# Gate and up products of two feed-forward blocks in Strassen's block form, the down product in 11 rounds

## The chip, the cores and the metric

The kernel runs on one core of a Trainium2 chip. The metric is device time in microseconds (us) for one execution. The engines are named as in the profile: PE is the matrix engine, PEld its weight loads, DVE the vector engine, ACT the scalar engine, POOL GpSimd, and SP issues the DMAs.

## The reference, cut to what matters

Two layers over 1088 tokens (1024 of a new stream, 64 of a running one), model width 1024, hidden width 2816, float32. Each layer has an input projection, two mixers, an output projection and a feed-forward block; the change touches the feed-forward block alone.

```python
def rmsnorm(x, g):
    xf = x.astype(jnp.float32)
    y = xf * lax.rsqrt(jnp.mean(xf * xf, axis=-1, keepdims=True) + RMS_EPS)
    return (y * g.astype(jnp.float32)).astype(x.dtype)

def swiglu(h, wg, wu, wd):
    return (jax.nn.silu(h @ wg) * (h @ wu)) @ wd
...
        x = x + swiglu(rmsnorm(x, norm_ffn_g[i]), ffn_w_gate[i], ffn_w_up[i], ffn_w_down[i])
```

## The kernel before

All activations lie feature-major: a tile is 128 features by tokens, and the 1088 tokens are split into three groups of 384, 384 and 320 columns (GROUPS, numbered 0, 1, 2). Every product is computed in two parts for accuracy: an operand is split into a rounded "hi" and a remainder "lo", and PE adds three matmuls per 128-deep k-step, hi x hi, hi x lo and lo x hi (lines 332 to 334).

All projections run as a list of stages (lines 292 to 298), each a row of output tiles of 128 features. For one output tile, SP loads the raw weights (L408), ACT rounds them to w_hi (L426), POOL subtracts to w_lo (L460), and pe_tile (L319) runs over the three groups, for each over all k-steps, into one PSUM bank per group. Weights and PSUM banks have two slots, so that tile n+1 runs while tile n is taken out of PSUM and tile n+2 is loaded. A feed-forward block takes the 22 hidden tiles in groups of 4, 6, 6 and 6 (FFN_GROUPS): for each group a stage of gate and up tiles in turn, 8 k-steps each, and then a stage of the 8 output tiles of the down product with 4 or 6 k-steps. Each group of a gate or up tile is scaled with rstd by DVE (L580); ACT applies Silu (L696), DVE multiplies (L716), ACT rounds to hid_hi (L730), POOL subtracts to hid_lo (L740). The down stage waits group by group for hid_lo and DVE adds its result to x (L752).

At the turn from the output projection into the block, DVE adds the last output tile to x group by group, ACT makes h_hi of all eight tiles of that group (L496), DVE h_lo (L504). POOL forms the sum of squares (L521, L524) during the output projection, one matmul with ones per group adds it over the partitions (L387), DVE (L562) and ACT (L570, L573) make rstd from it while PE already runs the second gate tile. At the end of the block of layer 0 the next stage's h_hi and h_lo are made tile by tile behind the last down stage, with three h_lo per output tile on DVE. Every engine takes its instructions in the order of the code; a wait on a semaphore holds all that is behind it on that engine.

## Time and profile before

| what | us |
|---|---|
| runs of the kernel (3) | 2963.70, 2969.49, 2971.42; median 2969.49 |
| the profiled execution | 2966.96 |
| its span, first to last instruction | 2965.2 |
| feed-forward block of layer 0, about | 855.8 to 1646.5 |
| feed-forward block of layer 1, about | 2152.8 to 2946 |

The profile is of one execution. Its page gives each engine's busy time as a share of the span and the span in 40 equal slices; other views give groups of instructions by line with count, busy time, mean duration and idle time before them, and single instructions in order of time. In rows of a timeline the first two numbers are start and duration in us; the times of a group row are "busy us, mean ns | idle us before it". Matmuls overlap, so the pace of PE is read from start to start and not from the durations.

### The profile page before, as it was taken

The numbers are of one execution on the slowest core, as the hardware profiler recorded it, in microseconds if no ns is written. First come the engines' busy times: TensorE is split into PE (matmuls) and PEld (weight loads), VectorE is DVE, ScalarE is ACT, GpSimd is POOL, SyncE is SP. The second block draws the span as 40 slices with busy tenths as digits, with TensorE's granted clock in tenths as the row PEclk, the third lists the DMA queues.
The fourth block names the chain that finished last, engine by engine and source line by source line (L and its number), as shares of the span: only waits on it lengthen the run. The fifth ranks groups of instructions, "written<-read, shape, count | busy, mean of one in ns | idle before, by whom it ended". The sixth has DMA issues, their size and how long they took to land.

```text
span 2965.2 us, 58310 instructions
## 1 busy us (share of the span) xinstructions
PE 2786.7 (94%) x24001; PEld 2642.1 (89%) x24001; DVE 1166.6 (39%) x2252; ACT 753.0 (25%) x1449; POOL 829.7 (28%) x628
## 2 busy tenths in 40 slices
PE   7997887789899999999999999898999999999997
PEld 6997765565899999999999999766999999999997
DVE  5137676655342221121123599964132221121123
ACT  4003334327232121121122211355131120211210
POOL 2121000001443232232236422221632332332345
PEclk9998999999999999999999999999999999999999
DMA  6594000000211111111111211202111111111112
GB/s 154 60 63 45 4 3 2 3 7 18 98 41 36 57 43 38 49 47 38 50 41 45 111 42 51 89 1 75 50 36 43 50 37 48 48 38 50 43 41 76
DMA packets 54147, 138.67 MB, mean 47 GB/s; under 512 B 7392, under 2 KB 23392, under 8 KB 53728
## 3 DMA queue, kind: packets, MB, share of 16 engines
q1 hardware_dynamic: 53984, 136.31, 18.3%
q8 instruction: 124, 2.03, 0.3%
q14 instruction: 39, 0.32, 0.0%
...
## 4 chain that ended last, share of the span: by engine, by line
PE 79%; issue 8%; DVE 7%; ACT 4%; POOL 1%; SPq 1%; DMA 1%; POOLq 0%; DVEq 0%; ACTq 0%
PE PS L332 22%; PE PS L334 22%; PE PS L333 22%; PE PS L1094 1%; PE PS L1497 1%; DVE h_lo L504 1%; PE PS L987 1%; POOL w_lo L460 1%; PE PS L1564 1%; PE PS L1538 1%; SPq L1834 1%; PE PS L1106 1%; DVE xx L1425 1%; PE PS L1058 1%; DMA w_raw<-in_w_oe 1%
## 5 line engine op out<-in xcount | busy, mean ns | idle before, releaser
L332 PE MATMUL PS<-h_hi,w_hi 128*128 128x384 f32 (+1 forms) x3456 | 1133.9, 328 | 37.4 <-DVE h_lo L504 26.0
L333 PE MATMUL PS<-h_lo,w_hi 128*128 128x384 f32 (+1 forms) x3456 | 1131.6, 327 | 0.0
L334 PE MATMUL PS<-h_hi,w_lo 128*128 128x384 f32 (+1 forms) x3456 | 1131.4, 327 | 0.0
L460 POOL TENSOR_TENSOR w_lo<-w_raw,w_hi 128x1024 fp32r<-128x1024 f32 (+2 forms) x208 | 473.9, 2278 | 1081.7 <-ACT w_hi L426 1081.7
L332 PEld LDWEIGHTS PS<-h_hi,w_hi 128*128 128x128 f32 x3456 | 651.6, 189 | 39.8 <-issue 38.0
L333 PEld LDWEIGHTS PS<-h_lo,w_hi 128*128 128x128 f32 x3456 | 651.6, 189 | 0.3
L334 PEld LDWEIGHTS PS<-h_hi,w_lo 128*128 128x128 f32 x3456 | 651.6, 189 | 0.0
L426 ACT ACTIVATE w_hi<-w_raw 128x1024 fp32r<-128x1024 f32 (+2 forms) x208 | 201.9, 971 | 892.0 <-PE PS L334 855.5
L334 PE MATMUL PS<-hid_hi,w_lo 128*128 128x384 f32 (+1 forms) x1056 | 346.9, 328 | 0.0
L332 PE MATMUL PS<-hid_hi,w_hi 128*128 128x384 f32 (+1 forms) x1056 | 346.7, 328 | 0.0
L333 PE MATMUL PS<-hid_lo,w_hi 128*128 128x384 f32 (+1 forms) x1056 | 346.6, 328 | 0.0
L752 DVE TENSOR_TENSOR x<-PS,x 128x384 f32 (+2 forms) x240 | 128.3, 535 | 544.3 <-PE PS L334 538.9
L580 DVE TENSOR_TENSOR gate_t<-PS,rstd 128x384 f32<-128x384 f32 x144 | 76.2, 534 | 410.8 <-PE PS L334 407.4
L580 DVE TENSOR_TENSOR up_t<-PS,rstd 128x384 f32<-128x384 f32 x144 | 77.1, 535 | 385.4 <-PE PS L334 385.4
L740 POOL TENSOR_TENSOR hid_lo<-hid_t,hid_hi 128x384 f32 (+1 forms) x132 | 127.8, 968 | 321.0 <-ACT hid_hi L730 321.0
L333 PEld LDWEIGHTS PS<-hid_lo,w_hi 128*128 128x128 f32 x1056 | 198.3, 188 | 0.0
L334 PEld LDWEIGHTS PS<-hid_hi,w_lo 128*128 128x128 f32 x1056 | 198.3, 188 | 0.0
L332 PEld LDWEIGHTS PS<-hid_hi,w_hi 128*128 128x128 f32 x1056 | 198.2, 188 | 0.0
L1744 DVE SCALAR_TENSOR_TENSOR zc<-u_buf,conv_par,zc 128x1118 f32<-128x1118 f32 x116 | 192.6, 1660 | 3.1
L730 ACT ACTIVATE hid_hi<-hid_t 128x384 f32 (+1 forms) x132 | 67.0, 507 | 439.5 <-DVE hid_t L716 439.5
L696 ACT ACTIVATE gate_t<-gate_t 128x384 f32<-128x384 f32 x132 | 66.5, 507 | 366.0 <-DVE gate_t L580 366.0
L521 POOL TENSOR_TENSOR gate_t<-x 128x384 f32 (+3 forms) x96 | 78.4, 817 | 115.2 <-DVE x L752 114.8
...
## 6 DMA issues: line engine op xcount, KB each, us to landing
w_raw<-in_w_gu SPq DMA_DIRECT2D x88, 512.0 KB, 3.4
...
w_raw<-in_w_e SPq DMA_DIRECT2D x20, 512.0 KB, 5.9
w_raw<-in_w_o SPq DMA_DIRECT2D x20, 512.0 KB, 3.5
...
x_home<-x SPq DMA_DIRECT2D x1, 4352.0 KB, 13.2
w_raw<-in_w_oe SPq DMA_DIRECT2D x8, 512.0 KB, 6.4
...
```

Of the source, the lines that this page charges most:

```text
L332: pe.matmul(out, w_h, a_h, start=k == 0, stop=False)
L333: pe.matmul(out, w_h, a_l, start=False, stop=False)
L334: last = pe.matmul(out, w_l, a_h, start=False, stop=k == kn - 1)
L426: act.activation(w_hi[slot][:, 0:kn, :], w_raw[slot][:, 0:kn, :], ACT.Copy).then_inc(sm["w_hi_ready"], 1)
L460: pool.tensor_tensor(w_lo[slot][:, 0:kn, :], w_raw[slot][:, 0:kn, :], w_hi[slot][:, 0:kn, :].bitcast(F32), ALU.subtract).then_inc(sm["w_lo ...
L521: pool.tensor_tensor(sq_t[:, g, 0:cn], x[:, ds(i, 1), c0:c0 + cn], x[:, ds(i, 1), c0:c0 + cn], ALU.mult).then_inc(sm["sq_done"], 1)
L580: ins = dve.tensor_tensor(out, PS[:, NG * slot + g, 0:cn], rstd[:, c0:c0 + cn], ALU.mult)
L696: act.activation(gate_t[:, g, 0:cn], gate_t[:, g, 0:cn], func).then_inc(sm["gate_ready"], 1)
L730: act.activation(hid_hi[:, ds(j, 1), c0:c0 + cn], hid_t[:, g % 2, 0:cn], ACT.Copy)\
L740: pool.tensor_tensor(hid_lo[:, ds(j, 1), c0:c0 + cn], hid_t[:, g % 2, 0:cn], hid_hi[:, ds(j, 1), c0:c0 + cn].bitcast(F32), ALU.subtract).t ...
L752: dve.tensor_tensor(x[:, ds(i, 1), c0:c0 + cn], PS[:, NG * slot + g, 0:cn], x[:, ds(i, 1), c0:c0 + cn], ALU.add).then_inc(sm["evac_done"], 1)
L1744: ins = dve.scalar_tensor_tensor(zc[:, :], u_buf[:, m, t:t + ZW], weight, zc[:, :], ALU.mult, ALU.add)
```

## The change

Only the two feed-forward blocks change, and what leads into and out of them.

**Gate and up.** A pair is one gate tile and one up tile of the same 128 hidden features. Its weights are cut into a low and a high half of the k-steps: gate low and high (A11, A12), up low and high (A21, A22), four k-steps each. The tokens of groups 0 and 1 are the two columns of Strassen's scheme in Winograd's form: seven block products P1 to P7 of four k-steps and 384 columns instead of eight. The sums that it needs of the weights are S1 = up low + up high, S2 = S1 - gate low, S3 = gate low - up low, S4 = gate high - S2 (dve_weight_sums, four DVE operations of 128x512 per pair). The sums over tokens are formed once per layer at the turn (t_hi and t_lo, three tiles of four k-steps, and t4, which takes the place of low k-steps of group 1 in h). Group 2 stays a plain product in four blocks, E1, E2 (gate) and F1, F2 (up). The eight half-tiles A11, A12, S2, S3, S1, A21, S4, A22 are "operands": each is rounded by ACT and subtracted by POOL as 128x512 into one of four half buffers, i % 4 (act_operand, pool_operand). The partial results go through five PSUM banks; ACT copies three of them out midway (first_copy), DVE adds and scales.

**Down.** After each two pairs (HID = 2) one round of the down product adds two k-steps for all 8 output tiles to x: 11 rounds per layer instead of 4 stages, 24 additions on DVE per round, four PSUM banks in turn, groups in the order 1, 2, 0. Its weights are four operands per round.

**Buffers, turn and ends.** Raw weights have three buffers instead of two (sp_ffn). All loops of the block are written out. At the turn DVE and ACT also make the token sums and split h by groups 0, 2, 1 (BLOCK_LIST). At the end the squares are made by ACT and summed by POOL (act_last_down, pool_ffn), and the next stage of layer 0 waits for all 24 parts of h_lo (h_complete). The diff, cut to what the text speaks of (a line of the form dve.wait_ge is a wait on a semaphore):

```diff
-HID = 6
-FFN_GROUPS = [(0, FT % HID)] + [(k, HID) for k in range(FT % HID, FT, HID)]
+HID = 2
+ROUNDS = FT // HID
+OP_END = (2, 4, 5, 6, 7, 8, 9, 11)
+A11, A12, S2, S3, S1, A21, S4, A22 = range(PAIR_OPS)
+P1, E1, P2, E2, P6, P7, P5, F1, P3, F2, P4 = range(1, 12)
+G0_SUM, G2_DONE, G0_DONE, U1_SUM, G1_DONE, U1_DONE, U2_DONE, U0_SUM, U0_DONE = range(1, 10)
+DOWN_BANKS = (5, 6, 7, BANK_B)
+DOWN_ORDER = (1, 2, 0)
...
+BLOCK_LIST = ([("h", k, 0) for k in range(KT)] + [("h", k, 2) for k in range(KT)]
+              + [("h", k, 1) for k in range(KH, KT)] + [("t4", k, 1) for k in range(KH)])
...
+def pe_block(pe, bank, parts, hi, lo, cn, first, last):
+    w_h, w_l = parts
+    out = PS[:, bank, 0:cn]
+    for k in range(KH):
+        pe.matmul(out, w_h[:, k, :], hi[:, k, :], start=first and k == 0, stop=False, skip_group_check=True)
+        pe.matmul(out, w_h[:, k, :], lo[:, k, :], start=False, stop=False, skip_group_check=True)
+        ins = pe.matmul(out, w_l[:, k, :], hi[:, k, :], start=False, stop=last and k == KH - 1,
+                        skip_group_check=True)
+    ins.then_inc(sm["pair_product"], 1)
...
+def pe_pair(pe, layer, p):
...
+    parts = pe_operand(pe, b + A11)
+    if p == 0:
+        pe.wait_ge(sm["evac_done"], bases[S_IN[layer] + 2] * NG - 1)
+    evacuated(G1_DONE)
+    blocks_ready(KH)
+    h_block(BANK_A, parts, low, 0)
+    if p == 0:
+        pe.wait_ge(sm["evac_done"], bases[S_IN[layer] + 2] * NG)
+    evacuated(G2_DONE)
+    blocks_ready(KT + KH)
+    h_block(BANK_E, parts, low, 2, last=False)
+    parts = pe_operand(pe, b + A12)
+    evacuated(G0_SUM)
+    if p and p % HID == 0:
+        pe.wait_ge(sm["down_added"], (layer * ROUNDS + p // HID) * KT * NG)
+    blocks_ready(KT)
+    h_block(BANK_B, parts, high, 0)
+    blocks_ready(2 * KT)
+    h_block(BANK_E, parts, high, 2, first=False)
+    if p == 0:
+        pe_stats(pe, 1 + 2 * layer)
+    parts = pe_operand(pe, b + S2)
+    pe.wait_ge(sm["first_copy"], 3 * q + 1)
+    tokens_ready(1)
+    t_block(BANK_A, parts, 1, False)
+    parts = pe_operand(pe, b + S3)
+    evacuated(U0_SUM)
+    tokens_ready(2)
+    t_block(BANK_D, parts, 2, True)
+    parts = pe_operand(pe, b + S1)
+    pe.wait_ge(sm["first_copy"], 3 * q + 2)
+    tokens_ready(3)
+    t_block(BANK_A, parts, 0, False)
+    parts = pe_operand(pe, b + A21)
+    evacuated(U2_DONE)
+    h_block(BANK_F, parts, low, 2, last=False)
+    parts = pe_operand(pe, b + S4)
+    pe.wait_ge(sm["first_copy"], 3 * q + 3)
+    blocks_ready(2 * KT + KH)
+    h_block(BANK_A, parts, high, 1, first=False)
+    parts = pe_operand(pe, b + A22)
+    h_block(BANK_F, parts, high, 2, first=False)
+    pe.wait_ge(sm["pair_evac"], 9 * q + U1_SUM)
+    blocks_ready(N_BLOCKS)
+    h_block(BANK_D, parts, low, 1, first=False)
...
+def pe_down(pe, layer, r):
+    n = layer * ROUNDS + r
+    q = layer * FT + HID * r + HID - 1
+    def products(i, v, g, kk, parts):
+        w_h, w_l = parts
+        m = v // NG % 2
+        out = PS[:, DOWN_BANKS[v % 4], 0:GROUPS[g][1]]
+        hi, lo = hidden_hi_part(kk, g), hidden_lo_part(kk, g)
+        if v < NG:
+            pe.wait_ge(sm["hid_lo_ready"], NG * (q - 1 + kk) + DOWN_ORDER.index(g) + 1)
+        pe.matmul(out, w_h[:, HID * m + kk, :], hi, start=kk == 0, stop=False)
+        pe.matmul(out, w_h[:, HID * m + kk, :], lo, start=False, stop=False)
+        return pe.matmul(out, w_l[:, HID * m + kk, :], hi, start=False, stop=kk == HID - 1)
+    def bank_free(v):
+        if r == 0 and v == 0:
+            pe.wait_ge(sm["stat_read"], (2 + 2 * layer) * NG)
+        if v == 3:
+            pe.wait_ge(sm["pair_evac"], 9 * q + G0_SUM)
+        if v >= 4 or (n and v != 3):
+            pe.wait_ge(sm["down_added"], n * KT * NG + v - 3)
+    for u in range(DOWN_OPS):
+        i = down_op(layer, r) + u
+        parts = pe_operand(pe, i)
+        for m in range(2):
+            events = [(6 * u + NG * m + e, g) for e, g in enumerate(DOWN_ORDER)]
+            if u == 0 and m == 0:
+                for v, g in events:
+                    bank_free(v)
+                    products(i, v, g, 0, parts)
+                for v, g in events:
+                    products(i, v, g, 1, parts).then_inc(sm["down_product"], 1)
+                continue
+            for v, g in events:
+                bank_free(v)
+                products(i, v, g, 0, parts)
+                products(i, v, g, 1, parts).then_inc(sm["down_product"], 1)
...
+def act_operand(act, i):
...
+        old_r, old = divmod(n - 4, ROUND_OPS)
+        if old < HID * PAIR_OPS:
+            q = layer * FT + HID * old_r + old // PAIR_OPS
+            act.wait_ge(sm["pair_product"], 11 * q + OP_END[old % PAIR_OPS])
+        else:
+            act.wait_ge(sm["down_product"], (layer * ROUNDS + old_r) * KT * NG + 6 * (old - HID * PAIR_OPS + 1))
...
+    act.activation(operand_parts(i)[0], operand_source(i), ACT.Copy).then_inc(sm["operand_hi"], 1)
...
+def act_out(act, layer):
...
+    act_scaled(act, layer, KH - 1)
+    act_blocks(act, layer, 0, KT)
+    act_tokens(act, layer, KH - 1)
+    act_blocks(act, layer, KT, 2 * KT)
+    act_first_copy(act, layer, 0)
+    act_operand(act, layer * LAYER_OPS + 2)
+    act_operand(act, layer * LAYER_OPS + 3)
+    act_blocks(act, layer, 2 * KT, N_BLOCKS)
...
+def act_pair(act, layer, p):
+    q = layer * FT + p
+    b = pair_op(layer, p)
+    def up_copy(g, event):
+        act.wait_ge(sm["pair_product"], 11 * q + event)
+        if q:
+            act.wait_ge(sm["hid_lo_ready"], NG * (q - 1) + DOWN_ORDER.index(g) + 1)
+        act.activation(up_part(g), PS[:, BANK_A, 0:384], ACT.Copy).then_inc(sm["first_copy"], 1)
+    def silu(g, step):
+        act.wait_ge(sm["pair_evac"], 9 * q + step)
+        act.activation(gate_part(g), gate_part(g), ACT.Silu).then_inc(sm["silu_done"], 1)
+    if p:
+        act_first_copy(act, layer, p)
+    act_operand(act, b + 4)
+    act_operand(act, b + 5)
+    up_copy(0, P6)
+    act_operand(act, b + 6)
+    if p == 0:
+        act_rstd(act, 1 + 2 * layer)
+    silu(0, G0_DONE)
+    silu(2, G2_DONE)
+    act_operand(act, b + 7)
+    up_copy(1, P5)
+    act_operand(act, b + 8)
+    act_operand(act, b + 9)
+    silu(1, G1_DONE)
+    act_operand(act, b + 10)
+    for n, g in enumerate(DOWN_ORDER):
+        act.wait_ge(sm["hid_ready"], NG * q + n + 1)
+        if layer * ROUNDS + p // HID:
+            act.wait_ge(sm["down_product"], (layer * ROUNDS + p // HID) * KT * NG)
+        act.activation(hidden_hi_part(p % HID, g), up_part(g), ACT.Copy).then_inc(sm["hid_hi_ready"], 1)
+    act_operand(act, b + 11)
...
+def act_last_down(act, layer):
...
+            to = sq_t[:, g, 0:GROUPS[g][1]] if i else sumsq[:, token_cols(g)]
+            act.activation(to, x[:, i, token_cols(g)], ACT.Square).then_inc(sm["square_done"], 1)
+            if layer == 0:
+                act_h(act, norm, 2, [(i, g)])
...
+def pool_pair(pool, layer, p):
+    q = layer * FT + p
+    b = pair_op(layer, p)
+    for i in range(b + 4, b + 11):
+        pool_operand(pool, i)
+    for n, g in enumerate(DOWN_ORDER):
+        pool.wait_ge(sm["hid_hi_ready"], NG * q + n + 1)
+        pool.tensor_tensor(hidden_lo_part(p % HID, g), up_part(g), hidden_hi_part(p % HID, g).bitcast(F32),
+                           ALU.subtract).then_inc(sm["hid_lo_ready"], 1)
+    pool_operand(pool, b + 11)
...
+def dve_weight_sums(dve, layer, p, parts=(S1, S2, S3, S4)):
...
+            ins = dve.tensor_tensor(s1, up[:, low, :], up[:, high, :], ALU.add)
+            ins = dve.tensor_tensor(s2, s1, gate[:, low, :], ALU.subtract)
+            ins = dve.tensor_tensor(gate[:, low, :], gate[:, low, :], up[:, low, :], ALU.subtract)
+            ins = dve.tensor_tensor(gate[:, high, :], gate[:, high, :], s2, ALU.subtract)
...
+def dve_out(dve, layer):
...
+    residual(KT - 1, 0)
+    dve_block_lo(dve, layer, 0, KT)
+    residual(KT - 1, 1)
+    dve_token_sums(dve, layer, KH - 1)
+    residual(KT - 1, 2)
+    dve_block_lo(dve, layer, KT, 2 * KT)
+    dve_weight_sums(dve, layer, 0, (S1, S2))
+    dve_token_lo(dve, layer, KH - 1, TOKEN_ORDER[:1])
+    dve_weight_sums(dve, layer, 0, (S3, S4))
+    dve_token_lo(dve, layer, KH - 1, TOKEN_ORDER[1:])
+    dve_block_lo(dve, layer, 2 * KT, 2 * KT + KH)
+    dve_rstd(dve, 1 + 2 * layer)
+    dve_block_lo(dve, layer, 2 * KT + KH, N_BLOCKS)
+    dve.wait_ge(sm["rstd_ready"], (2 + 2 * layer) * NG)
...
+def dve_pair(dve, layer, p):
...
+    product(P2)
+    dve.wait_ge(sm["first_copy"], 3 * q + 1)
+    dve.tensor_tensor(gate_part(0), PS[:, BANK_B, 0:384], gate_part(0), ALU.add).then_inc(sm["pair_evac"], 1)
+    product(E2)
+    scaled(gate_part(2), PS[:, BANK_E, 0:320], 2)
+    evacuated(G0_SUM)
+    scaled(gate_part(0), gate_part(0), 0)
+    product(P7)
+    dve.wait_ge(sm["first_copy"], 3 * q + 3)
+    dve.tensor_tensor(up_part(1), PS[:, BANK_D, 0:384], up_part(1), ALU.add).then_inc(sm["pair_evac"], 1)
+    product(P3)
+    scaled(gate_part(1), PS[:, BANK_A, 0:384], 1)
+    evacuated(U1_SUM)
+    scaled(up_part(1), up_part(1), 1)
+    if p % HID < HID - 1:
+        dve_weight_sums(dve, layer, p + 1)
+    product(F2)
+    if q:
+        dve.wait_ge(sm["hid_lo_ready"], NG * (q - 1) + DOWN_ORDER.index(2) + 1)
+    scaled(up_part(2), PS[:, BANK_F, 0:320], 2)
+    product(P4)
+    dve.wait_ge(sm["first_copy"], 3 * q + 2)
+    dve.tensor_tensor(up_part(0), PS[:, BANK_D, 0:384], up_part(0), ALU.add).then_inc(sm["pair_evac"], 1)
+    hidden(0, 1, U1_DONE, 3)
+    evacuated(U0_SUM)
+    scaled(up_part(0), up_part(0), 0)
+    hidden(1, 2, U2_DONE, 2)
+    hidden(2, 0, U0_DONE, 1)
...
+def dve_down(dve, layer, r):
+    n = layer * ROUNDS + r
+    last = r == ROUNDS - 1
+    for i in range(KT):
+        for g in DOWN_ORDER:
+            v = down_event(i, g) - 1
+            dve.wait_ge(sm["down_product"], n * KT * NG + v + 1)
+            dve.tensor_tensor(x[:, i, token_cols(g)], PS[:, DOWN_BANKS[v % 4], 0:GROUPS[g][1]],
+                              x[:, i, token_cols(g)], ALU.add).then_inc(sm["down_added"], 1)
+        if last and layer == 0 and i:
+            dve_h(dve, 2, 2, [(i - 1, g) for g in DOWN_ORDER], 2 * KT * NG + (i - 1) * NG)
+        if not last and i == KT // 2:
+            dve_weight_sums(dve, layer, HID * (r + 1))
+    if last and layer == 0:
+        dve_h(dve, 2, 2, [(KT - 1, g) for g in DOWN_ORDER], 2 * KT * NG + (KT - 1) * NG)
...
+    pe_stage(pe, S_IN[1], h_hi, h_lo, h_complete(pe, 2), norm=2)
```

## Rows read from the trace of the kernel before

**Rows 1.** Page: granted PE clock in 40 slices, tenths of full speed.
```profile
PEclk9998999999999999999999999999999999999999
```

**Rows 2.** Windows, block of layer 0: length, busy PE, PEld, DVE, ACT, POOL; clock.
```profile
868.00:1660.00 792.00, 790.43 (x4783) 789.10 (x4784) 179.91 (x322) 155.26 (x242) 270.89 (x191) 1.00 0.15 49
```

**Rows 3.** Timeline of PE, gate and up tiles: start, duration, line, operands, shape.
```profile
952.77 0.34 PE L332 MATMUL PS<-h_hi,w_hi 128*128 128x384 f32 x1
...
953.29 0.31 PE L332 MATMUL PS<-h_hi,w_hi 128*128 128x320 f32 x1
...
956.37 0.31 PE L332 MATMUL PS<-h_hi,w_hi 128*128 128x320 f32 x1
...
956.81 0.33 PE L332 MATMUL PS<-hid_hi,w_hi 128*128 128x384 f32 x1
```

**Rows 4.** Timeline of PE, a down tile: first and sixth of six matmuls.
```profile
1200.93 0.34 PE L334 MATMUL PS<-hid_hi,w_lo 128*128 128x384 f32 x1
...
1201.81 0.34 PE L333 MATMUL PS<-hid_lo,w_hi 128*128 128x384 f32 x1
```

**Rows 5.** Timeline of PE at the turn, in brackets idle before and releaser.
```profile
860.84 0.42 PE L332 MATMUL PS<-h_hi,w_hi 128*128 128x384 f32 x1 [0.73 <-DVE h_lo L504]
...
868.17 0.39 PE L332 MATMUL PS<-h_hi,w_hi 128*128 128x320 f32 x1 [2.92 <-DVE h_lo L504]
```

**Rows 6.** Timeline of PE, first matmul after the block of layer 0.
```profile
1647.78 0.41 PE L332 MATMUL PS<-h_hi,w_hi 128*128 128x384 f32 x1 [1.31 <-DVE h_lo L504]
```

**Rows 7.** Timeline of DVE, ACT and POOL around a hidden tile.
```profile
957.00 0.49 DVE L580 TENSOR_TENSOR up_t<-PS,rstd 128x320 f32<-128x320 f32 x1 [2.21 <-PE PS L334]
...
958.21 0.47 ACT L730 ACTIVATE hid_hi<-hid_t 128x320 fp32r<-128x320 f32 x1 [2.86 <-DVE hid_t L716]
...
958.76 0.88 POOL L740 TENSOR_TENSOR hid_lo<-hid_t,hid_hi 128x320 fp32r<-128x320 f32 x1 [2.32 <-ACT hid_hi L730]
...
876.35 1.42 DVE L580 TENSOR_TENSOR gate_t<-PS,rstd 128x384 f32<-128x384 f32 x3 [1.73 <-ACT rstd L573]
878.29 0.56 DVE L580 TENSOR_TENSOR up_t<-PS,rstd 128x384 f32<-128x384 f32 x1 [0.52 <-PE PS L334]
878.88 0.56 DVE L716 TENSOR_TENSOR hid_t<-up_t,gate_t 128x384 f32<-128x384 f32 x1
```

**Rows 8.** Groups by line and shape: busy us, mean ns | idle before.
```profile
L716 DVE TENSOR_TENSOR hid_t<-up_t,gate_t 128x384 f32<-128x384 f32 x88 | 49.4, 562 | 16.5 <-DVE up_t L580 15.9
L1339 DVE TENSOR_TENSOR sa<-PS,sa_mask 128x768 f32<-128x768 f32 x36 | 34.0, 955 | 25.9 <-PE PS L1066 25.5
L730 ACT ACTIVATE hid_hi<-hid_t 128x384 f32 x72 | 37.8, 525 | 254.0 <-DVE hid_t L716 254.0
L426 ACT ACTIVATE w_hi<-w_raw 128x512 fp32r<-128x512 f32 x16 | 10.1, 628 | 61.0 <-PE PS L334 61.0
L740 POOL TENSOR_TENSOR hid_lo<-hid_t,hid_hi 128x384 f32 x72 | 72.8, 1011 | 172.7 <-ACT hid_hi L730 172.7
L460 POOL TENSOR_TENSOR w_lo<-w_raw,w_hi 128x512 fp32r<-128x512 f32 x16 | 20.7, 1293 | 68.9 <-ACT w_hi L426 68.9
```

**Rows 9.** DVE beside POOL: timeline at the turn, group of the last down stage.
```profile
855.05 3.00 DVE L504 SCALAR_TENSOR_TENSOR h_lo<-x,gains,h_hi 128x384 fp32r<-128x384 f32 x3
...
857.97 2.19 DVE L504 SCALAR_TENSOR_TENSOR h_lo<-x,gains,h_hi 128x384 fp32r<-128x384 f32 x4
...
855.20 1.13 POOL L521 TENSOR_TENSOR gate_t<-x 128x384 f32<-128x384 f32 x1 [4.14 <-DVE x L752]
...
L504 DVE SCALAR_TENSOR_TENSOR h_lo<-x,gains,h_hi x24 | 21.5, 948 | 0.0
```

**Rows 10.** Page, DMA issues: KB each, median us from issue to landing.
```profile
w_raw<-in_w_gu SPq DMA_DIRECT2D x88, 512.0 KB, 3.4
```

**Rows 11.** Timeline of ACT at the turn: Exp, table load.
```profile
875.03 1.29 ACT L573 ACTIVATE rstd<-rstd 128x384 f32<-128x384 f32 x3
876.33 1.28 ACT L696 ACT_TABLE_LOAD   x1
```

495 lines of the change are left out of this document (335 added, 160 removed).

## The prediction

> **What bounds the kernel now.** I read the page's clock line first, then the table of windows, then PE's own rows in time. The granted clock is 1.00 in the block [rows 2], its upper level (2.4 GHz), and under nine tenths in no slice of the span but the fourth [rows 1]. Inside a block PE is busy 790.4 of 792 us, while DVE has 180, ACT 155 and POOL 271 us [rows 2]: the block is PE-bound, and every matmul taken out of it counts in full as long as nobody else is made to end last. One 384-column matmul costs 0.1735 us from start to start, one of 320 columns 0.1466 us [rows 3]. PE's waits are at the turn (0.73 and 2.92 us) [rows 5] and 1.31 us at the end [rows 6]; from the up tiles into a down tile it goes without one, the first hid matmul starting at the usual 0.147 [rows 3].
>
> **The matmuls: -91.6 us.** A pair (one gate and one up tile) now takes 48 k-steps of 3 groups, 96 matmuls of 384 columns and 48 of 320. After, groups 0 and 1 take seven blocks of 12 instead of eight, group 2 its four blocks as before: 84 and 48. So 12 matmuls of 384 go per pair; 2 layers x 22 pairs x 12 = 528, times 0.1735 = 91.6 us [rows 3]. A pair falls from 23.7 to 21.6 us. The down product keeps its number of matmuls (48 of each group per round, 23.7 us), but comes in 11 rounds of two pairs, not in 4 groups.
>
> **The round change: +61.6 us, the largest cost.** Before, the hidden tile of a stage's last pair was finished group by group while PE still worked on the next group, and PE never waited there. Now the last block of a pair, P4, belongs to all that is left: dve_pair does the sum of up group 0, hidden of group 1, scale, hidden of 2, hidden of 0, in that order and all behind the wait for P4; ACT rounds each, POOL subtracts each, and PE needs all three low parts for the second k-step of the first down tile. Zero at the end of P4: DVE starts at 0.2 after the next matmul's start, as at 956.81 and 957.00 [rows 3, 7], its next operation follows after 0.47 (three in 1.42), so hidden of group 1 is ready at 0.2 + 0.47 + 0.56 = 1.23; ACT 0.03 + 0.525 gives 1.8; POOL 0.08 + 1.01 gives 2.9; PE 3.0 [rows 7, 8]. Until then it has nine matmuls of the first k-step, 1.5 us. POOL then goes 0.88 and 1.01 us apart, so PE ends the three tiles at 5.6 instead of 2.96: **2.6 us** per round. A POOL operation that meets a DVE one with two SBUF operands makes one of them wait [rows 9], which shifts the third part, to 2.95 in all. I take 2.8; ends 2.3 and 3.4. 22 rounds: 61.6 (51 to 75).
>
> **Inside the pairs: 0.** Per operand ACT needs 0.63 and POOL 1.29 us [rows 8], 0.7 + 1.3 = 2 us from a free buffer to a ready operand, and a buffer of four comes free at least three blocks (5.5 us) before it is needed. POOL has 8 x 1.29 + 3 x 0.97 = 13.2 of 21.6 us. The tightest covers are two ACT copies: up group 0 is copied after P6 (ends at 9.7, copied by 10.5) and P5 overwrites at 11.8; the copy after P5 (13.9, copied by 14.6) is needed at 15.6. So 1.0 to 1.3 us of F1 and P7 hide them. DVE's weight sums in the even pair (4 x 0.69, between the rows of 384 and 768 elements, 0.56 and 0.96 [rows 8]) put off the tail of that pair by 0.8 us; the next who wants it is the copy before P6, with 2 us left. Loads land in 3.4 us [rows 10]; the tightest, the up tile of the odd pair, is released at 12.6 and wanted at 18.6. If this cover is gone, half a microsecond per pair costs 22 us.
>
> **Weight sums in the down product: +2.** After the fifth tile DVE has four sums before its next addition, 4 x 0.69 with overlap 2.5 us. PE may run four banks ahead, 4 x 0.99 us, and its bank comes free about when it wants it. Ends 0 and 0.5 us in each of 20 rounds; I take 0.1.
>
> **The down matmuls' pitch: -2.6.** With hid as the moving operand a 384-column matmul takes 0.176 us, not 0.1735 [rows 3, 4], for a reason that I do not see in the trace; the hidden tiles lie elsewhere after. Kept: 0. Gone: 2112 x 0.0025 = 5.3. I take the middle.
>
> **The turn into the block: +13.** Statistics cost PE the same as before. Before it waits 3.65 us [rows 5]. After, three things queue on DVE behind the residual of group 0: eight low parts of group 0, the residual of group 1, four chained token sums (0.6 each), the residual of group 2, low parts of group 2. E1 needs that last residual and four of those low parts, 5.4 to 9 us after the out product's end, and P1 covers only 2.1: 3 to 5 us. Later ACT has in one queue eight splits (4 us), three operands, the copy, a table load (1.28), Ln and Exp (1.29 for Exp, Ln a little longer) and a second table load [rows 11], two Silus, one operand, and only then the copy that P3 waits for; Silu itself waits for DVE's scaling with rstd. That is ready 4 to 5 us after PE wants it; before, the second PSUM set covered this. With 0.4 to 2 at S1, 8.7 to 12.1 us instead of 3.65: +6.5 per layer, 13 in all (9 to 20).
>
> **The ends: +11 and +1.** In the last round of layer 0 DVE also makes the next stage's low parts: per tile three additions (1.42) and three dve_h of about 0.9 (mean 0.948 in the same place before, with POOL at work [rows 9]), 4.1 us against PE's 2.97. It ends at 39 us where PE ends at 26.4, and the next stage now waits for all 24 parts: 12.5 less the 1.31 that it waited before, +11 (5 to 14). In layer 1 the last addition goes through ACT's square and POOL's sum as it went through POOL's two operations: +1.
>
> **Sum.** -91.6 + 61.6 + 2 - 2.6 + 13 + 11 + 1 = -5.6 us. The profiled execution took 2966.96 us (span 2965.2), so 2961.4; it lies 2.5 us under the median of the runs, 2969.49, and inside them. I give **2962**. What can be told from no change is about 0.3%, 8.9 us, so the forecast itself is "no difference that can be measured", with a lean to faster.
>
> **Rivals.** (1) *DVE and POOL shut each other out: slower, 2990.* Nearly all new DVE work reads two SBUF operands (six operations a pair, eight weight sums a round) and POOL works more densely than before. In the turn of before, three DVE operations took 3.00 us beside POOL, and the next four 2.19 us without it [rows 9]. The Trainium skill, "SBUF — State Buffer", section "Who interferes with whom", says that such a DVE instruction contends with a POOL one that reads SBUF, and that the pair of ports is an exclusive lock held for the whole instruction. As far as that row goes, the trace agrees with it. Place and price, from the rows: a round change of 3.4 instead of 2.8 (+13), the sums late by 0.4 (+8), the last round at 4.6 us per tile (+3.5), turns 4 us longer (+8): +27 us, 2988 to 2994. It decides from 3.5 us per round change on. Against it: at the moment of the chain only hidden of groups 2 and 0 meet POOL. (2) *The low ends: faster, 2940.* The chain at 2.3 (50.6), the slower pitch gone (-5.3), no wait at the sums, turns +10, end +8, +1: -27. For it: code without loops has gaps of 0.03 us between dependent operations [rows 7], 878.29 and 878.88. (3) *The copies come late: slower, 2983.* If ACT is held by an operand that waits for PE in front of the copy of P5, the 1.0 us of cover is gone; half a microsecond in each of 44 pairs is +22. Against it: every wait ahead of the copy ends 2 us earlier. That the change does not do what it says can hardly be: the matmuls are counted in the code and PE has no idle time that could absorb the saving.
>
> **How the numbers follow.** Forecast (-16 to +6) 0.45; rival 2 0.26; rival 1 0.19; rival 3 0.10. A third of the forecast's case lies beyond -8.9 us. Faster by over 0.3%: 0.26 + 0.14 = 0.40; slower: 0.19 + 0.07 = 0.26; within: 0.34. The range takes in the price of rivals 1 and 2, 2938 to 2990.
>
> **What would show it.** Right: PE idle some 2.8 us in each of 22 places, in front of a down matmul, released by POOL's hid_lo; about 528 fewer matmuls at an unchanged pitch; a wait for DVE's h_lo at the end of layer 0 of over 10 us; a wait for an ACT copy in the first pair of each layer. Wrong: waits spread over all 44 pairs (rival 3), hid_lo or the DVE operations well above 1.01 and 0.56 us (rival 1), or waits under 2.3 us per round (rival 2). A lower granted clock in the block would break the whole sum; nothing in the rows speaks for it, since it stays at 1.00 through the waits of the turn [rows 1, 5].

## The result and the profile after

The changed kernel takes 3001.95 us (median of four runs, 2996.80 to 3004.38) where the kernel before, run beside it, takes 2970.45: a ratio of 1.0094, with a 95% interval of 1.0063 to 1.0124. By the ratio it is slower by about 28 us. The prediction was 2962 us with a range of 2938 to 2990: too low by 40 us, on the wrong side of no change, and outside its range. The profiled executions are 29.8 us apart (2996.80 and 2966.96; spans 2995.0 and 2965.2), and the ledger below is made for these.

Page of the changed kernel: busy time of each engine with its share and instructions, then the granted PE clock in 40 slices.

```profile
PE 2742.8 (92%) x23473; PEld 2574.2 (86%) x23473; DVE 1583.3 (53%) x2952; ACT 963.2 (32%) x1953; POOL 1030.9 (34%) x860
...
PEclk9999999989999999999999999899999999999998
```

The matmuls went as promised: 23473, where the page of the kernel before has x24001, exactly 528 fewer. The clock line hardly differs from that of before [rows 1], because a slice of 75 us hides what happens in 3 us. Windows laid on single places of the trace show it. Columns as in [rows 2]: PE, PEld, DVE, ACT and POOL busy, then the granted clock.

```profile
856.20:859.60 3.40, 3.40 (x11) 2.93 (x10) 3.35 (x5) 1.43 (x4) 1.43 (x2) 0.50 0.00 0
863.00:866.40 3.40, 3.40 (x13) 3.40 (x14) 3.30 (x8) 0.95 (x3) 0.00 (x0) 0.50 0.00 0
886.90:890.30 3.40, 3.40 (x13) 3.40 (x13) 1.21 (x3) 0.53 (x1) 1.71 (x2) 0.50 0.50 154
...
920.00:923.40 3.40, 3.35 (x20) 3.35 (x21) 1.92 (x4) 0.00 (x0) 1.05 (x1) 1.00 0.33 92
990.20:992.40 2.20, 2.20 (x8) 2.20 (x8) 0.56 (x1) 0.00 (x0) 0.50 (x1) 0.50 0.27 47
1061.20:1063.40 2.20, 2.20 (x9) 2.20 (x8) 0.56 (x1) 0.00 (x0) 0.53 (x1) 0.50 0.33 54
...
890.50:1655.00 764.50, 736.44 (x4369) 724.63 (x4368) 349.36 (x619) 232.42 (x442) 352.18 (x292) 0.98 0.14 44
...
1658.30:1671.90 13.60, 4.74 (x15) 4.77 (x16) 8.72 (x10) 4.99 (x8) 7.06 (x5) 0.50 0.86 332
```

The first three rows are the turn, the next three are the first three round changes, then the rest of the layer-0 block, and last the passage to the next stage. A granted clock of 0.50 is the lower of the two levels, 1.2 GHz. Before, the whole block was at 1.00 [rows 2]; after, the clock is at half for 3.4 us three times at each turn, after 7 of the 11 round changes of each layer (the second and third here, not the first), and for 13.6 us behind layer 0 (1658.30 to 1671.90, the last row). What PE did before each fall is in its rows. Here are two round changes of layer 0, the first without a fall, the second with one. Columns: start, duration, line, operands, shape, and in brackets the idle time and its releaser.

```profile
915.75 0.31 PE L900 MATMUL PS<-hid_hi,w_lo 128*128 128x320 f32 x1
...
916.24 0.33 PE L900 MATMUL PS<-hid_hi,w_lo 128*128 128x384 f32 x1
917.94 0.45 PE L898 MATMUL PS<-hid_hi,w_hi 128*128 128x384 f32 x1 [1.37 <-POOL hid_lo L1105]
...
919.09 0.41 PE L898 MATMUL PS<-hid_hi,w_hi 128*128 128x320 f32 x1 [0.34 <-POOL hid_lo L1105]
...
920.05 0.44 PE L898 MATMUL PS<-hid_hi,w_hi 128*128 128x384 f32 x1 [0.27 <-POOL hid_lo L1105]
...
920.67 0.34 PE L898 MATMUL PS<-hid_hi,w_hi 128*128 128x384 f32 x1
...
987.60 0.45 PE L898 MATMUL PS<-hid_hi,w_hi 128*128 128x384 f32 x1 [1.37 <-POOL hid_lo L1105]
...
988.75 0.41 PE L898 MATMUL PS<-hid_hi,w_hi 128*128 128x320 f32 x1 [0.35 <-POOL hid_lo L1105]
...
989.71 0.69 PE L898 MATMUL PS<-hid_hi,w_hi 128*128 128x384 f32 x1 [0.22 <-POOL hid_lo L1105]
...
990.51 0.52 PE L900 MATMUL PS<-hid_hi,w_lo 128*128 128x384 f32 x1
990.83 0.52 PE L898 MATMUL PS<-hid_hi,w_hi 128*128 128x384 f32 x1
```

From the last product of the first k-step (916.24) to the first product behind the second (920.67) PE takes 4.43 us for ten matmuls (seven of 384 columns, three of 320) that need 1.65 at the pitches of [rows 3]: the round change costs **2.78 us**. In the second one the pitch after it is 0.32 us instead of 0.1735: that is the half clock, for some ten matmuls. The waits of the two are alike to 0.05 us, yet only one is followed by a fall; what else decides, these rows don't show.

The turn of layer 0 and the end of its block, PE's rows with a wait:

```profile
855.78 0.42 PE L802 MATMUL PS<-h_hi,w_hi 128*128 128x384 f32 x1 [2.92 <-DVE x L1207]
862.87 0.50 PE L802 MATMUL PS<-h_hi,w_hi 128*128 128x320 f32 x1 [3.23 <-DVE h_lo L1197]
874.57 0.78 PE L405 MATMUL PS<-sumsq,ones 128*128 128x320 f32 x2 [3.04 <-DVE rstd L574]
885.79 0.41 PE L802 MATMUL PS<-h_hi,w_hi 128*128 128x384 f32 x1 [2.45 <-ACT up_t L1030]
...
1639.38 0.41 PE L898 MATMUL PS<-hid_hi,w_hi 128*128 128x320 f32 x1 [1.68 <-DVE x L1285]
...
1667.16 0.66 PE L348 MATMUL PS<-h_hi,w_hi 128*128 128x384 f32 x1 [10.90 <-DVE h_lo L516]
```

PE is idle for 11.6 us in four places of this turn (11.8 in that of layer 1), where before it was 3.65 in two [rows 5]. In the last round of layer 0 PE waits for DVE's additions (this row and three like it, 6.7 us in all), and then 10.9 us for the last low part, against 1.31 [rows 6].

**The ledger.** Starts of PE's last out product, last down product and so on cut both spans into stretches (before: 855.64, 1646.16, 2152.67, 2943.19; after: 852.55, 1655.93, 2176.71, 2972.38). The block of layer 0 grew by 12.9 us, that of layer 1 by 5.2, the passage from layer 0 to the end of layer 1's out product by 14.3 (11.8 of it up to the next statistics), the rest by -3.1 and +0.6: 29.9 in all. For the turn the table takes what PE's rows there need beyond the pitches of [rows 3], from start to start, less the same before: 12.7 us in each layer, of which 8.7 lie at the waits and 4.0 in matmuls at the slower pitch.

| term | predicted | measured |
|---|---|---|
| 528 matmuls | -91.6 | -91.6, same pitch |
| waits in 22 round changes | +61.6 | +61.2 (22 x 2.78) |
| half clock after round changes | 0 | +19 (by fill_round, below) |
| turns: waits | +13 | +17.4 (2 x 8.7) |
| turns: half clock | 0 | +8 (2 x 4.0; fill_both, below, gets back only 3 to 4 of it) |
| last round of layer 0 and behind it | +11 | +19.2 (7.4 of delay in the round, 11.8 behind) |
| weight sums in the down product | +2 | 0, no wait seen |
| pitch of the down matmuls | -2.6 | -5.3 (gone: 0.174 from 931.47 to 932.34) |
| end of layer 1, and stretches outside the blocks | +1 | 0 |
| sum | -5.6 | +28, of 29.9 |

### The profile page after: what moved, and what is told of

Its sections match the earlier page's. It is cut to its first block, busy times and chain, and to the rows that moved or that the text cites. A ratio compares the mean times of both kernels' runs of the same rounds, so it can differ in the third digit from the quotient of the medians.

```text
span 2995.0 us, 56511 instructions
## 1 busy us (share of the span) xinstructions
PE 2742.8 (92%) x23473; PEld 2574.2 (86%) x23473; DVE 1583.3 (53%) x2952; ACT 963.2 (32%) x1953; POOL 1030.9 (34%) x860
## 4 chain that ended last, share of the span: by engine, by line
PE 72%; DVE 9%; issue 8%; ACT 4%; POOL 4%; SPq 1%; DMA 1%; POOLq 0%; DVEq 0%; ACTq 0%
PE PS L802 10%; PE PS L804 10%; PE PS L803 10%; PE PS L898 5%; PE PS L899 5%; PE PS L900 5%; PE PS L348 4%; PE PS L350 4%; PE PS L349 4%; POOL hid_lo L1105 2%; PE PS L2029 2%; PE PS L1626 2%; SPq L2366 1%; PE PS L1519 1%; PE PS L2096 1%
## 5 line engine op out<-in xcount | busy, mean ns | idle before, releaser
L1095 POOL TENSOR_TENSOR w_lo<-w_raw,w_hi 128x512 fp32r<-128x512 f32 x352 | 435.6, 1238 | 525.1 <-ACT w_hi L955 523.2
L348 PE MATMUL PS<-h_hi,w_hi 128*128 128x384 f32 (+1 forms) x1344 | 444.2, 331 | 40.0 <-DVE h_lo L516 28.2
L802 PE MATMUL PS<-h_hi,w_hi 128*128 128x384 f32 (+1 forms) x1408 | 457.5, 325 | 17.4 <-DVE h_lo L1197 9.6
L804 PE MATMUL PS<-h_hi,w_lo 128*128 128x384 f32 (+1 forms) x1408 | 457.0, 325 | 0.0
L803 PE MATMUL PS<-h_lo,w_hi 128*128 128x384 f32 (+1 forms) x1408 | 456.9, 325 | 0.0
L349 PE MATMUL PS<-h_lo,w_hi 128*128 128x384 f32 (+1 forms) x1344 | 442.8, 329 | 0.0
L350 PE MATMUL PS<-h_hi,w_lo 128*128 128x384 f32 (+1 forms) x1344 | 442.6, 329 | 0.0
L1285 DVE TENSOR_TENSOR x<-PS,x 128x384 f32<-128x384 f32 x528 | 274.5, 534 | 211.3 <-PE PS L900 211.3
L955 ACT ACTIVATE w_hi<-w_raw 128x512 fp32r<-128x512 f32 x352 | 220.3, 627 | 488.2 <-PE PS L900 321.2
L348 PEld LDWEIGHTS PS<-h_hi,w_hi 128*128 128x128 f32 x1344 | 255.7, 190 | 41.2 <-issue 39.5
L464 POOL TENSOR_TENSOR w_lo<-w_raw,w_hi 128x1024 fp32r<-128x1024 f32 x56 | 151.7, 2708 | 399.8 <-ACT w_hi L440 399.8
L802 PEld LDWEIGHTS PS<-h_hi,w_hi 128*128 128x128 f32 x1408 | 267.2, 190 | 19.3 <-issue 13.9
L804 PEld LDWEIGHTS PS<-h_hi,w_lo 128*128 128x128 f32 x1408 | 267.6, 190 | 0.0
L803 PEld LDWEIGHTS PS<-h_lo,w_hi 128*128 128x128 f32 x1408 | 267.5, 190 | 0.0
L349 PEld LDWEIGHTS PS<-h_lo,w_hi 128*128 128x128 f32 x1344 | 255.6, 190 | 0.2
L350 PEld LDWEIGHTS PS<-h_hi,w_lo 128*128 128x128 f32 x1344 | 255.5, 190 | 0.0
```

The source lines that it names most:

```text
L348: pe.matmul(out, w_h, a_h, start=k == 0, stop=False)
L349: pe.matmul(out, w_h, a_l, start=False, stop=False)
L350: last = pe.matmul(out, w_l, a_h, start=False, stop=k == kn - 1)
L802: pe.matmul(out, w_h[:, k, :], hi[:, k, :], start=first and k == 0, stop=False, skip_group_check=True)
L803: pe.matmul(out, w_h[:, k, :], lo[:, k, :], start=False, stop=False, skip_group_check=True)
L804: ins = pe.matmul(out, w_l[:, k, :], hi[:, k, :], start=False, stop=last and k == KH - 1, skip_group_check=True)
```

## The experiments

All were timed beside the kernel before, three rounds each; the ratio is to that kernel, and the changed kernel's is 1.0094.

**1. Is it PE's standing still that the clock follows?** Throw-away matmuls in the waits of the round change, FILL = (8, 3, 2) of them:

```
+                        bank_free(3)
                         for v, g in events:
+                            for _ in range(FILL[v]):
+                                pe.matmul(PS[:, DOWN_BANKS[3], 0:384], parts[0][:, 0, :], hidden_hi_part(0, 1),
+                                          start=True, stop=True)
                             products(i, v, g, 1, parts).then_inc(sm["down_product"], 1)
```

> The changed kernel with 13 throw-away matmuls (384 columns, into a PSUM bank that is free just then) in each round change: 8, 3 and 2 of them ahead of the three products of the second k-step, where PE waits 1.53, 0.53 and 0.40 us. They take 13 x 0.1735 = 2.26 of the 2.46 us, so the wait is not longer and the work not less; only PE does not stand still. Theory (the half-clock windows after 7 of 11 round changes per layer come from PE's standing still there): the 14 windows go, 1.6 us each, so 22 us: 2997 - 22 = 2975, and the granted clock is 1.00 between the turn and the end of a layer. Rival (the clock falls because DVE, ACT, POOL and PE together do more in this block): the windows stay and the time is 2997 or a few us more.

Measured: 2983.07 us, ratio 1.0028 (1.0011 to 1.0044), some 20 us under the changed kernel where 22 were expected. Its profile, from the turn to the last round of layer 0 (columns as above):

```profile
890.00:1640.00 750.00, 746.54 (x4504) 737.29 (x4502) 343.83 (x611) 229.25 (x435) 349.61 (x291) 1.00 0.15 46
```

The clock is at 1.00, DVE, ACT and POOL as busy as before, and all 14 falls at round changes are gone. The blocks of the two layers are shorter by 9.0 and 10.0 us: 1.4 us for each fall, a little under the 1.6 expected. The rival, that the clock falls with the load of all engines, is out: the load rose. 286 additional matmuls made the kernel faster.

**2. Take the wait itself away.** The last block is no longer that of the group with the longest chain, and what can be multiplied beforehand is:

```
-            h_block(BANK_F, parts, high, 2, first=False)
             pe.wait_ge(sm["pair_evac"], 9 * q + U1_SUM)
             blocks_ready(N_BLOCKS)
             h_block(BANK_D, parts, low, 1, first=False)
+            h_block(BANK_F, parts, high, 2, first=False)
...
+            scaled(gate_part(0), gate_part(0), 0)
...
+            scaled(gate_part(2), gate_part(2), 2)
             product(P3)
...
+            hidden(1, U1_DONE)
...
+            product(P4)
+            dve.wait_ge(sm["first_copy"], 3 * q + 2)
+            dve.tensor_tensor(up_part(0), PS[:, BANK_D, 0:384], up_part(0), ALU.add).then_inc(sm["pair_evac"], 1)
+            hidden(0, U0_SUM)
             product(F2)
...
-            scaled(up_part(2), PS[:, BANK_F, 0:320], 2)
-            product(P4)
...
-            hidden(0, 1, U1_DONE, 3)
-            evacuated(U0_SUM)
-            scaled(up_part(0), up_part(0), 0)
-            hidden(1, 2, U2_DONE, 2)
-            hidden(2, 0, U0_DONE, 1)
+            hidden(2, M2_DONE)
```

The order of the down groups becomes 1, 0, 2 with it, and hidden of group 2 reads its product out of PSUM.

> The changed kernel with a shorter chain behind a pair's last block and nothing left out: P4 goes ahead of F2, the hidden tile of group 1 is multiplied before the wait for P4, and the activated gates of groups 0 and 2 are multiplied with rstd beforehand, so that behind P4 there is one sum and one product and behind F2 one product. Worked out as in the prediction, all three low parts are ready when PE wants them. Theory: the 2.46 us in 22 round changes go (43 to 54 us) and with them the 14 half-clock windows (22 us): 2997 - 70 = 2927 (2918 to 2940), granted clock 1.00 from the turn to the end of the layer. Rival 1 (the clock falls with the load of the engines): 2947, and windows stay. Rival 2 (DVE and POOL shut each other out, which sets the length of the chain): more than half of the wait stays, 2965 or more.

Measured: 2919.32 us, ratio 0.9824 (0.9795 to 0.9854): some 80 us under the changed kernel where 70 were expected (inside the range of 2918 to 2940), and faster than the kernel before. In the trace no round change waits, and the clock is at 1.00 again:

```profile
890.00:1618.00 728.00, 719.92 (x4384) 718.36 (x4385) 362.82 (x621) 232.43 (x446) 367.63 (x295) 1.00 0.15 47
```

The two blocks are shorter by 42.0 and 41.1 us. That is 11 x 2.78 = 30.6 of waits and 9 to 10 of half clock in each, as the ledger has them; in layer 0 the turn is 1.6 us shorter besides. Rival 2 (DVE and POOL set the chain's length) falls: DVE's work on two SBUF operands has not become less, and nothing waits.

**3. Put the wait back, in two sizes.** From here on the order is that of short_chain. POOL makes the first low part two times more (held_chain) or three times more (held_longer), with the same values each time, so that it is done later; the diff is that of the first:

```
+                if p % HID == HID - 1 and n == 0:
+                    for again in range(2):
+                        pool.tensor_tensor(hidden_lo_part(1, g), up_part(g), hidden_hi_part(1, g).bitcast(F32),
+                                           ALU.subtract).then_inc(sm["held"], 1)
+                        pool.wait_ge(sm["held"], 2 * (layer * ROUNDS + p // HID) + again + 1)
                 pool.tensor_tensor(hidden_lo_part(p % HID, g), up_part(g), hidden_hi_part(p % HID, g).bitcast(F32),
```

> The shortened chain (short_chain, 2919 us) with POOL making the low part of group 1 three times instead of once in each round change, the same values each time, so that only the time at which the low parts come is put off by two POOL operations. By short_chain's rows the low parts are then ready at 988.1, 989.1 and 990.0 where PE wants them at 987.05, 987.6 and 988.1: waits of 1.05, 0.5 and 0.4 us, 2.0 us per round change, 44 us in all. Theory (a wait of this kind is what lets the clock fall): half-clock windows come back after more than half of the round changes, 14 or more times 1.6 us, 22 us: 2919 + 66 = 2985. Rival (the windows had to do with the order of blocks or with what DVE and ACT did there, not with the wait): no windows, 2919 + 44 = 2963.

Measured: 2968.06 us, ratio 0.9973 (0.9962 to 0.9984). The delay per round change came out as meant, 2.06 us from start to start, but the clock fell after only **one** of the 22. The time is near that of the rival (2963) and far from that of the theory (2985): so the theory as stated failed here. Either the falls need something else that the new order had removed, or the wait was too short. So the same again with one more operation:

> As held_chain, but POOL makes the low part of group 1 four times in each round change, so PE's wait there grows from the 2.06 us measured in held_chain (half clock after 1 of 22 round changes) to 3.1 us, above the 2.63 us of the changed kernel (14 of 22). Theory (the clock falls after such a wait, the more surely the longer it is): half-clock windows after at least 14 of 22 round changes, 1.6 us each: 2968 + 22 x 1.05 + 22 to 35 = 3013 to 3026. Rival (the windows of the changed kernel came from its order of blocks): 0 to 2 windows, 2968 + 23 = 2991.

Measured: 3017.53 us, ratio 1.0146 (1.0117 to 1.0174), within the theory's 3013 to 3026 and far from the rival's 2991. The longest wait of one round change in held_chain and of one in held_longer, and two windows behind such waits of held_longer:

```profile
997.33 0.44 PE L899 MATMUL PS<-hid_hi,w_hi 128*128 128x384 f32 x1 [1.04 <-POOL hid_lo L1111]
...
996.18 0.45 PE L899 MATMUL PS<-hid_hi,w_hi 128*128 128x384 f32 x1 [2.12 <-POOL hid_lo L1111]
```

```profile
928.00:931.00 3.00, 3.00 (x18) 3.00 (x19) 1.77 (x4) 0.00 (x0) 0.94 (x1) 1.00 0.30 66
997.00:1000.00 3.00, 2.89 (x10) 2.86 (x10) 1.61 (x3) 0.00 (x0) 1.96 (x3) 0.50 0.07 7
```

Half clock follows 19 of 22 round changes. The 49 us over held_chain are 22 x 1.1 of longer waits (3.14 for 2.06 us) and 18 more falls at 1.4. So the falls come back under the new order of the blocks: it is not the order that they need. Over the four kernels the delay per round change and the falls behind 22 of them go together: none and 0 (short_chain), 2.06 us and 1, 2.78 us and 14 (the changed kernel), 3.14 us and 19. The longest single idle time grows with it (1.04, 1.37 and 2.12 us), so these runs don't tell which of the two counts.

**4. The turn.** First, the wait that the prediction had not listed, for the third statistics product:

```
+            dve_rstd(dve, 1 + 2 * layer)
             dve_block_lo(dve, layer, 2 * KT, 2 * KT + KH)
-            dve_rstd(dve, 1 + 2 * layer)
```

> The changed kernel with DVE's three rstd operations ahead of the four low parts of group 1 instead of behind them, so that the third statistics matmul of the turn doesn't wait 3.52 us for its bank. Theory: 2.5 us less in each of two turns, and one of the three half-clock windows of a turn may go with it (1.6 us): 5 to 8 us, 2989 to 2992. Rival (the low parts of group 1 are then late for P3, or Ln and Exp on ACT end the turn anyway): what is saved there comes back at the wait before P6 or P3, within 2 us of 2997.

Measured: 2997.86 us, ratio 1.0089 (1.0056 to 1.0122): the 2989 to 2992 expected were missed, and from the time alone it can't be told from the changed kernel. In the trace the wait of 3.04 us is gone at both turns and the blocks are 1.7 and 1.8 us shorter; three half-clock stretches per turn stay, and there are 16 falls after round changes instead of 14, which takes back 1.4 us per layer. Then the waits of the turn filled as in experiment 1, on top of fill_round (DVE's order is again that of the changed kernel):

```
             parts = pe_operand(pe, b + A11)
+            busy(BANK_D, 17, False)
...
+            busy(BANK_D, 20)
             pe.wait_ge(sm["evac_done"], bases[S_IN[layer] + 2] * NG)
...
-                pe_stats(pe, 1 + 2 * layer)
+                pe_stats(pe, 1 + 2 * layer, lambda: busy(BANK_D, 18))
...
+            busy(DOWN_BANKS[0], 15)
             parts = pe_operand(pe, b + S4)
```

> fill_round (2983 us) with throw-away matmuls in the turn's waits too: 17 ahead of P1, 20 ahead of E1, 18 ahead of the third statistics matmul, 15 ahead of P3, each just shorter than PE's wait there, into banks that are free. Theory 1 (the three half-clock windows of a turn cost 1.6 us each): no window at the turn, 2 x 3 x 1.6 = 10 us less, 2973. Theory 2 (two of the three windows lie ahead of a wait for DVE that ends at the same time however fast PE came there, so only the last one counts): no window, but 3 us less, 2980. If the waits are not what lets the clock fall, the windows stay and the time is 2983 or more.

Measured: 2977.55 us, ratio 1.0010 (0.9998 to 1.0023), 5.5 us under fill_round, with intervals that overlap (the profiled executions are 1.0 us apart the other way, as all that lies outside the two blocks took 5 us longer in this one). No half clock is left between the out product and the last round of layer 0. The window of the turn, then the last matmul of the out product and the first of E1:

```profile
861.00:893.00 32.00, 29.20 (x168) 27.70 (x167) 23.63 (x37) 20.34 (x40) 12.87 (x11) 1.00 0.06 17
...
858.66 0.31 PE L351 MATMUL PS<-h_hi,w_lo 128*128 128x320 f32 x1
...
869.01 0.39 PE L805 MATMUL PS<-h_hi,w_hi 128*128 128x320 f32 x1 [1.48 <-DVE h_lo L1214]
```

Counted from the last matmul of the out product, the blocks are shorter by 2.4 and 1.6 us against fill_round, 4 in all: near the 3 of the second theory and far from the 10 of the first. The rows show why. E1 starts 10.3 us after the out product in the changed kernel (862.87 less 852.55) and here (869.01 less 858.66): PE comes to E1 sooner and waits for DVE until the same moment. Of the 4 us of slow matmuls in a turn only what lies behind its last wait is got back, 1.6 us against the changed kernel. With both fillings the blocks are 11.4 and 11.6 us shorter than those of the changed kernel, and by the ratios the time falls by 0.84% of the kernel before, 25 us, though nothing that PE waits for comes earlier.

**5. The end of layer 0.** The first tile behind layer 0 taken k-step by k-step, so that it need not wait for all 24 low parts:

```
+            for k in range(KT - 1):
+                pe.wait_ge(sm["h_lo_ready"], h * KT * NG + NG * (k + 1))
+                row(0, k)
+                row(2, k)
+            pe.wait_ge(sm["h_lo_ready"], (h + 1) * KT * NG)
+            row(0, KT - 1)
+            for k in range(KT):
+                row(1, k)
+            row(2, KT - 1)
-            pe_tile(pe, base, 0, kn, hi, lo, before)
```

> The changed kernel where the first tile after layer 0 goes k-step by k-step over groups 0 and 2, each k-step as soon as DVE's low parts of it are there, instead of waiting for all 24 parts. PE then has 42 matmuls (some 7 us) within the wait of 11.24 us. Theory: about 7 us less, and 2 to 3 more if the half-clock windows behind that wait (13.6 us long) become shorter: 2987 to 2990. Rival (DVE, not PE, sets the time there to the end, and the clock stays low while PE waits piecewise): less than 4 us.

Measured: 2997.15 us, ratio 1.0075 (1.0050 to 1.0099). From the last down product to the statistics it takes 19.1 us instead of 25.3: 6.2 us less, close to the 7 of the 42 matmuls, but the time shows only about 5 of it, and the 2987 to 2990 expected were missed; in this trace half clock follows 16 round changes instead of 14, at 1.4 us each. Half clock stays behind the layer, for 6.8 us. This order only hides a part of the wait, which DVE's pace sets, and the next run asks what sets that pace. It leaves out most of the sum of squares:

```
-                    pool.tensor_tensor(sumsq[:, token_cols(g)], sumsq[:, token_cols(g)], sq_t[:, g, 0:GROUPS[g][1]],
+                    pool.tensor_tensor(sumsq[:, GROUPS[g][0]:GROUPS[g][0] + 8], sumsq[:, GROUPS[g][0]:GROUPS[g][0] + 8], sq_t[:, g, 0:8],
                                        ALU.add).then_inc(sm["square_sum"], 1)
```

> The changed kernel, where POOL's additions of squares in the last round of a layer take 8 columns instead of 384 or 320; the statistics of the next norm are left out by that. Theory (POOL's operations beside them are what makes DVE's low parts take 1.24 us there): the low parts take 0.55 to 0.6 us, DVE keeps up with PE (1.4 + 1.7 = 3.1 us per tile against 2.97), the waits of 4 x 2.0 us in the last round of layer 0 go, the wait of 11.24 us behind it falls to 2 to 3, and the half-clock window there gets shorter: 18 to 20 us less, 2978. Rival (1.24 us is what an operation of three operands with an fp32r result costs by itself): no change but POOL's own end in layer 1, 2995 or more.

Measured: 2989.52 us, ratio 1.0047 (1.0031 to 1.0063), some 14 us less where 18 to 20 were expected (8.1 in the block of layer 0, 5.4 behind it; half clock follows 16 round changes here too, which takes some 3 us back). DVE's low parts at the end of layer 0, groups by shape, first in the changed kernel:

```profile
L516 DVE SCALAR_TENSOR_TENSOR h_lo<-x,gains,h_hi 128x384 fp32r<-128x384 f32 x16 | 20.7, 1296 | 0.0
```

and with POOL's additions cut to 8 columns, where the last two rows are the one low part that meets a longer POOL operation:

```profile
L516 DVE SCALAR_TENSOR_TENSOR h_lo<-x,gains,h_hi 128x384 fp32r<-128x384 f32 x16 | 11.2, 705 | 0.0
...
1652.72 2.41 POOL L464 TENSOR_TENSOR w_lo<-w_raw,w_hi 128x1024 fp32r<-128x1024 f32 x1
1653.39 2.15 DVE L516 SCALAR_TENSOR_TENSOR h_lo<-x,gains,h_hi 128x384 fp32r<-128x384 f32 x1
```

The same DVE instruction takes 1.30 us beside POOL's additions and 0.71 on average where these have 8 columns; fifteen of the sixteen now take 0.61. The waits in the round are gone. The one behind it still is 5.21 us, because a remaining POOL operation, the weights' low part of the next stage (2.4 us), meets one of DVE's low parts, which takes 2.15 us there, and because the last tile's work comes after PE has ended. Here the Trainium skill's rule that the prediction weighed for its first rival ("SBUF — State Buffer", section "Who interferes with whom": a DVE instruction with two SBUF inputs contends with a POOL one that reads SBUF) agrees with the trace.

**6. A version of it all.** short_chain, with the k-step order behind layer 0 and a new order at the turn:

```
             residual(KT - 1, 0)
-            dve_block_lo(dve, layer, 0, KT)
+            dve_block_lo(dve, layer, 0, KH)
             residual(KT - 1, 1)
+            residual(KT - 1, 2)
+            dve_block_lo(dve, layer, KH, 2 * KT)
             dve_token_sums(dve, layer, KH - 1)
-            residual(KT - 1, 2)
-            dve_block_lo(dve, layer, KT, 2 * KT)
-            dve_weight_sums(dve, layer, 0, (S1, S2))
...
                 act_rstd(act, 1 + 2 * layer)
+                act_operand(act, b + 7)
+                up_copy(1, P5)
             silu(0, G0_DONE)
```

> short_chain, with rows_end, and with another order at the turn: the blocks of group 2 are rounded before the high half of group 0, all three residuals of the last out tile and the low parts go ahead of the token sums on DVE, the weight sums S1 and S2 are made while DVE waits for the last out tiles, P1 waits for the sixth out tile only, the third statistics product has a bank of its own, and ACT makes the copy for P3 ahead of the two Silus. Theory (the turn is a chain of DVE's and ACT's queues, as the rows say): the waits of 3.2, 4.0, 3.5, 0.4 and 2.8 us fall to about 4 us in all, 9 us less per turn, and two to three half-clock windows per turn with them (3 to 5 us); the end of layer 0 gives 6 as rows_end did: 2919 - 25 - 6 = 2888 (2880 to 2900). Rival (the turn is bound by the sum of DVE's work beside POOL, whatever its order): less than 3 us per turn, 2907.

Measured: 2900.71 us, ratio 0.9751 (0.9735 to 0.9768): 2.5% under the kernel before. It missed its forecast of 2888, and 2880 to 2900 too, by a hair. The blocks are 6.9 and 6.3 us shorter than in short_chain, not 12 to 14, and the end gave 6.9. What is left at the turn of layer 0, and in the last row the longest wait at that of layer 1:

```profile
855.27 0.41 PE L835 MATMUL PS<-h_hi,w_hi 128*128 128x384 f32 x1 [0.34 <-DVE h_lo L1234]
860.21 0.39 PE L835 MATMUL PS<-h_hi,w_hi 128*128 128x320 f32 x1 [2.63 <-DVE h_lo L1234]
863.37 0.66 PE L835 MATMUL PS<-h_hi,w_hi 128*128 128x384 f32 x1 [0.80 <-DVE h_lo L1234]
883.08 0.41 PE L835 MATMUL PS<-h_hi,w_hi 128*128 128x384 f32 x1 [1.06 <-DVE up_t L1295]
...
2145.69 0.66 PE L835 MATMUL PS<-t_hi,w_hi 128*128 128x384 f32 x1 [3.03 <-POOL w_lo L1132]
```

The rival was half right. In layer 0 the waits fell from 11.6 to 4.8 us, and DVE is busy 33.4 of the 35 us there, so that its sum of work can well be the bound now, which no run tested. In layer 1 they fell from 11.8 to 7.2, with DVE busy 28.3 of 35 us, and the longest is ended by POOL. In each layer one stretch of half clock (6.8 us) stays, behind the waits of 2.63 and 3.03.

## Why the prediction was wrong, step by step

- **The step that failed: "nothing in the rows speaks for it".** The prediction named a lower granted clock as what would break its sum and set it aside, since the clock "stays at 1.00 through the waits of the turn". Those rows show two waits, 0.73 and 2.92 us, each between long stretches of full work [rows 5], and a slice of [rows 1] is 74 us long; from them nothing follows for 22 waits of nearly 3 us that are broken into three, or for a turn with four waits of 2.5 to 3.2 us in 30 us. The trace of the kernel before did hold a sign, outside the blocks. In a mixer PE waited three times within 11 us, and the clock was at half right behind the last of these waits:

```profile
468.36 2.07 PE L987 MATMUL PS<-y_var,head_ones 128*128 128x363 f32 x6 [2.00 <-ACT y_var L908]
471.99 2.10 PE L987 MATMUL PS<-kh,head_ones 128*128 128x363 f32 x6 [1.56 <-DVE kh L1290]
477.07 3.79 PE L987 MATMUL PS<-pb,g 128*128 128x363 f32 x6 [2.98 <-DVE y_mid L1302]
...
477.30:480.60 3.30, 3.30 (x6) 1.50 (x5) 2.31 (x2) 0.00 (x0) 0.00 (x0) 0.50 0.00 0
```

In the changed kernel the falls cost 19 us at the round changes and 8 us of slow matmuls at the turns; filling the waits got back 23 us in the blocks of the profiled executions, and 25 by the ratios. With the waits filled the kernel comes to 2977.55, inside the range and a statistical tie with the kernel before, which is what the prediction called its forecast.

- **The matmuls, -91.6:** right, in number and pitch.
- **The round change, +61.6:** right, to half a microsecond, though the parts came differently. DVE began 0.2 us after the next matmul had started, as predicted; hidden of group 1 took the 0.55 us assumed; the first low part was ready 2.9 us after P4, the predicted 2.9. The next two followed 1.15 and 0.96 us later, for the predicted 0.88 and 1.01. (The prediction's own terms end the three tiles at 5.4 us, not at its 5.6; measured were 5.7.) DVE's last product took 1.35 us beside POOL, and it did not matter, since POOL was the later of the two.
- **The turn, +13:** the waits are 11.6 us, within the predicted 8.7 to 12.1, and that is luck in part. E1's wait (3.23) came as predicted, 3 to 5. The copy for P3 did hold PE, but for 2.45 us instead of 4 to 5, and S1 did not wait at all. Two waits were missed: P1's for DVE (2.92) and that of the third statistics product behind DVE's queue (3.04). Nor does the range follow from its terms: 3 to 5, 4 to 5 and 0.4 to 2 give 7.4 to 12, and 9 less the 2.1 of P1 is 6.9, not 5. The clock came on top.
- **The end of layer 0, +11:** a term that was mis-sized. The low parts were set at 0.9 us, from the mean in the same place before [rows 9]; they took 1.24 (1.30 and 1.12 by shape), and 24 x 0.34 is the 8 us that are missing. The row of before held a mean with less POOL work beside it; the 0.6 us of the unhindered instruction were in the trace too, and the distance between them was the sign that the price depends on how dense POOL's work is.
- **Rival 1** (DVE and POOL shut each other out) was right in one place, the last round of layer 0, at 4.9 us per tile where it had priced 4.6. In the round changes, where it should have decided the case, it did not.
- **Rival 2** had the pitch of the down matmuls (gone) and no wait at the weight sums; **rival 3** did not occur, no wait for a copy stands inside the pairs but at the turn.

What stays open: why the same wait is followed by half clock in 14 of 22 places and not in the other 8, and why the single wait of 2.92 us of the kernel before was followed by none.
